# Attention with every TensorE matmul of a full chunk on 64 rows: value products as two couples of key halves, head and modulation products by row halves in two banks

## The chip, the cores and the metric

The kernel runs on the 8 cores of one Trainium2 chip, one sample of the batch on each core, with the same program and no exchange between them. The metric is the device time of one execution in microseconds (us), that of the slowest core. Lower is better.

## The reference

Two layers of a diffusion backbone over 2048 latent tokens and 256 context tokens per sample, width 1024. What matters here is the attention inside each layer, and the vectors that modulate the next layer:

```python
def token_mixers(z, k, v, q_gain, ...):
    q = rmsnorm(z[..., OFF_Q:OFF_K].reshape(b, n, N_HEADS, HEAD_DIM), q_gain)   # 8 heads of 64
    if rope is not None:
        q, k = apply_rope(q, cos, sin), apply_rope(k, cos, sin)
    if ctx_kv is not None:                    # latent queries read latent and context keys
        k = jnp.concatenate([k, ctx_kv[0]], axis=1)
        v = jnp.concatenate([v, ctx_kv[1]], axis=1)
    o_attn = attend_blocked(q, k, v) @ w_br_attn
    ...

# attend_blocked: 2 key/value heads, 4 query heads on each
    s = jnp.einsum("bqkgd,bskd->bkgqs", qq, k).astype(jnp.float32) * scale
    p = jax.nn.softmax(s, axis=-1).astype(v.dtype)
    return jnp.einsum("bkgqs,bskd->bqkgd", p, v)

def adaln(cvec, w_mod, b_mod):                # for latent and context, once per layer
    return (jax.nn.silu(cvec) @ w_mod + b_mod).reshape(cvec.shape[0], 6, D_MODEL)
```

Three other mixers (short convolution, Fourier, pooling), gates, an output projection and a gated feed-forward part follow in each layer. They are not touched.

## The kernel before

Everything stays in SBUF, features on the partitions and tokens along the free axis. There are five token tiles: tile 0 is the context (256 tokens), tiles 1 to 4 the latent tokens (512 each). Each engine runs one program of its own in strict order; a helper keeps the semaphores, so `at(name)` is the event that something was made and `free(name)` that it was used up. Every TensorE matmul is issued by the helper at L732; the profile shows them all under that line and tells them apart by their tiles.

**A chunk** is one token tile (`ti`) of one head couple `j` (two query heads, `hh` 0 and 1, one on partitions 0 to 63 and one on 64 to 127). `chunks_of(l)` gives 16 chunks of latent queries, each against 18 key tiles of 128 keys, and in layer 0 four short chunks of context queries against two key tiles. **A pair** is one key tile of a chunk, for both heads. For a pair TensorE makes two score matmuls (64 rows of contraction each, one on either half of the rows, into two banks); ScalarE takes one Exp over both banks (L1246) into one of three buffers in `mreg`; TensorE makes two value matmuls (128 keys of contraction, `VA` as weights) that add up in banks 4 and 5. Scores use banks 0 and 1 or 2 and 3 in turn and run two pairs ahead of the values. `VA` holds for each key tile the values of head 0, a block of ones and the values of head 1, so that a product gives the numerator on one half of the partitions and the denominator on the other.

**Beside the pairs** of a chunk `beside(ci, ki)` gives TensorE other work, by the number `ki` of the pair: one step of the next head's query projection in each of pairs 0 to 7 (`q_proj`, bank 6), that head's rotation and sum of squares at pair 10 (`q_rot`, `q_ss`, banks 6 and 7), and from pair 12 on the modulation products of layer 1 (`mod_steps`, two blocks of 16 matmuls in each of chunks 0 to 11 of layer 0). In chunks 12 to 14 of layer 0 a context head (`side_head`) is projected too.

**The other engines, per chunk.** VectorE's order is: the quotient of the chunk before (two copies of banks 4 and 5, L1523; two copies of the denominators; reciprocal, L1530; two products, L1534 the last); then the next head, `q_copy` (copy out of the bank, L1488; scaling by the gain, L1490) and `q_turn` (rotary products L1502 and L1504, final product L1507); then the two additions of each modulation block (L1332). GpSimd squares the head's copy (`q_square`, L1713) and adds the rotary products (L1686); its queue also issues the loads of the weights ring (L1673). ScalarE runs the Exps in order, with the head's reciprocal root (Ln L1120 and Exp L1123, by `q_rstd`) behind the Exp of pair 11. The next chunk's first scores, given out at pair 16, need the finished head.

Of the kernel before, what the change touches and what calls it, by code (L numbers as in the profile page):

```python
# [10 lines left out]
ALU = mybir.AluOpType  # L11
# [491 lines left out]
def build_once(first):  # L503
# [24 lines left out]
    with contextlib.ExitStack() as es:  # L528
# [183 lines left out]
        def tensor_program(e):  # L712
# [128 lines left out]
            for l in range(DEPTH):  # L841
# [120 lines left out]
                def q_proj(h, ks, b):  # L962
                    _, _, j, ti = h
                    wn = ("win", l, 6 + j // 2)
                    w = ring8(wn)
                    if ks[0] == 0:
                        claim("qp", h, b=b)
                        pe.wait_ge(at(*wn), at("hT", l, 0, ti, 7))
                    ins = mm(bank("qp", h)[:, 0:CW[ti]], [(w[:, k, (j % 2) * 128:(j % 2 + 1) * 128], hT[:, k, cols(ti)]) for k in ks],
                             ks[0] == 0, ks[-1] == 7)  # L970
                    if ks[-1] == 7:
                        ins.then_inc(*up(acc_done, ("qp", h), frees=[wn] if h == last_head(l, j // 2) else []))

# [15 lines left out]
                q_proj(h, range(8), 6)  # L989
# [3 lines left out]
                def beside(ci, ki):  # L993

                    if len(chunks_l[ci][2]) == 2:
                        return
                    h = next_head(l, ci)
                    if h and ki < 8:
                        q_proj(h, [ki], 6)
                    if h and ki == 10:  # L1000
                        if h[3]:
                            q_rot(h, 6)
                        q_ss(h, 7)
                    if ci and ki == 3 and side_head(l, ci - 1):
                        q_ss(side_head(l, ci - 1), 7)
                    h = side_head(l, ci)
                    if h and 13 <= ki < 17:
                        q_proj(h, [2 * ki - 26, 2 * ki - 25], 7)
                    if mods_in(l, ci) and ki >= 12:
                        blk = mods_in(l, ci)[(ki - 12) // 3]  # L1010
                        n = (ki - 12) % 3
                        if n == 0:
                            claim("md", l + 1, blk, b=7 - blk % 2)
                            pe.wait_ge(at("scb"), at("wmod", l + 1, blk))
                        mod_steps(l + 1, blk, [range(0, 6), range(6, 11), range(11, 16)][n])

                scores(l, 0)
                scores(l, 1)
                for pi, (ci, ki) in enumerate(pairs_of_l):
                    beside(ci, ki)  # L1020
                    if pi + 2 < len(pairs_of_l):
                        scores(l, pi + 2)
                    ti, j, kts = chunks_l[ci]
                    kt = kts[ki]
                    first_, last_ = ki == 0, ki == len(kts) - 1
                    W = CW[ti]
                    p = mh2_at(("p", l, pi))
                    for hh in range(2):
                        if first_:
                            claim("av", l, ci, hh, b=4 + hh)  # L1030
                        pe.wait_ge(at("p", l, pi), at("V", l, tile_of(kt)), at("ones", l))
                        ins = mm(banks[4 + hh][:, 0:W], [(VA[:, kt, hh * 64:hh * 64 + 128], p[:, hh, 0:W])], first_, last_)
                    ins.then_inc(*up(acc_done, *([("av", l, ci)] if last_ else []), frees=[("p", l, pi)]))
# [70 lines left out]
        def scalar_program(e):  # L1104
# [70 lines left out]
            for l in range(DEPTH):  # L1175
# [149 lines left out]
        def vector_program(e):  # L1325
# [101 lines left out]
            for l in range(DEPTH):  # L1427
# [56 lines left out]
                def q_copy(h):  # L1484
# [3 lines left out]
                    e.tensor_copy(qc, bank("qp", h)[:, 0:W]).then_inc(*up(head_done, ("qc", h), frees=[("qp", h)]))  # L1488
# [48 lines left out]
                q_copy(("q", l, 0, 1))  # L1537
                q_turn(("q", l, 0, 1))
                for ci in range(len(chunks_l)):
# [9 lines left out]
                    for blk in mods_in(l, ci):  # L1549
                        mod_block(l + 1, blk)  # L1550
# [366 lines left out]
```

## Time and profile before

| | us |
|---|---|
| time, median of 3 runs | 2985.15 (2976.7 to 2986.77) |
| profiled execution, slowest core (core 3), first to last instruction | 2978.3 |
| fastest core of it | 2966.2 |
| TensorE busy in it | 2702.6 |
| VectorE, ScalarE, GpSimd busy | 1832.0, 1467.3, 469.5 |
| layer 0 attention, in the span | about 300 to 645 |
| layer 1 attention, in the span | about 1780 to 2100 |

The profile is one execution on the slowest core. "Busy" is the time in which at least one instruction of an engine runs; a matmul that follows another overlaps its end, so the distance of their starts counts, not their length. The three runs are device times, the span is counted from the first to the last instruction on one core.

### The profile page before, as it was taken

To read this page: it belongs to the slowest core of one execution; us is meant where nothing else is said; L and a number is where in the kernel's file an instruction comes from. 1 tells how busy PE (TensorE), PEld (TensorE's weight loads), DVE (VectorE), ACT (ScalarE), POOL (GpSimd) and SP (SyncE) were. 2 spreads that over 40 slices of the span, in tenths; PEclk is the share of its full clock that TensorE was granted. 3 is DMA by queue.
4 is the path that set the end of the run, shared out by engine and by line. 5 is a ranking of instruction groups with operands and counts; after the bars stand their busy time and mean duration, and the time that the engine had idled before them with its cause. 6 is when DMAs were issued, how large, how long until landed. Compare 5 with 4: busy or idle time off the path is not lost.

```text
span 2978.3 us, 44258 instructions; the slowest of 8 cores (2966.2 to 2978.3 us)
## 1 busy us (share of the span) xinstructions
PE 2702.6 (91%) x14156; PEld 1225.3 (41%) x14156; DVE 1832.0 (62%) x2473; ACT 1467.3 (49%) x2128; POOL 469.5 (16%) x507
## 2 busy tenths in 40 slices
PE   4669899989999989999986789999999999999996
PEld 3336233225455445554543352222444433444443
DVE  0513455555446679888897234555445568888897
ACT  5614899952222653332227349999322265333235
POOL 0100111123443310000000001111343330000000
PEclk8779999989999999999998899999999999999998
DMA  9451233021121031220210310000221203122202
GB/s 215 90 126 33 51 54 53 15 40 29 35 45 27 9 62 31 42 37 15 36 30 15 87 19 9 4 4 15 45 45 26 45 16 59 20 43 43 43 15 114
DMA packets 44158, 129.86 MB, mean 44 GB/s; under 512 B 4384, under 2 KB 5536, under 8 KB 43936
## 3 DMA queue, kind: packets, MB, share of 16 engines
q0 software_dynamic: 31264, 94.52, 18.5%
q1 hardware_dynamic: 12672, 32.50, 3.4%
q8 instruction: 124, 2.03, 0.3%
q14 instruction: 98, 0.80, 0.1%
HBM read 213.12 MB, written 8.39 MB: 74 GB/s over the span
## 4 chain that ended last, share of the span: by engine, by line
PE 81%; ACT 6%; DMA 5%; DVE 4%; issue 3%; POOL 0%; DVEq 0%; ACTq 0%; SPq 0%; POOLq 0%
PE ps L732 80%; DMA big<-x 2%; ACT mreg L1246 2%; DMA mreg<-dftl 2%; DVE tf L1523 1%; DMA ring<-wmod 1%; ACT hT L1137 1%; ACT hT L1116 1%; ACT hT L1263 1%; PE ps L820 0%; ACT mreg L1116 0%; ACT L1120 0%; PE ps L1090 0%; DVE KTt L1637 0%; DMA out<-hT 0%
## 5 line engine op out<-in xcount | busy, mean ns | idle before, releaser
L732 PE MATMUL ps<-hT,ring 128*128 128x512 bf16 (+1 forms) x6416 | 1447.4, 371 | 23.9 <-ACT hT L1263 7.8
L732 PEld LDWEIGHTS ps<-hT,ring 128*128 128x128 bf16 x6416 | 630.1, 99 | 720.8 <-issue 57.9
L1246 ACT ACTIVATE mreg<-ps 128x1024 bf16<-128x1024 f32 (+1 forms) x584 | 561.6, 1025 | 56.9 <-PE ps L732 47.3
L1256 ACT ACTIVATE tb<-ps 128x512 bf16<-128x512 f32 (+1 forms) x288 | 164.4, 573 | 484.5 <-PE ps L732 472.3
L1149 ACT ACTIVATE pbuf<-ps 128x512 bf16<-128x512 f32 (+1 forms) x396 | 218.5, 570 | 356.4 <-PE ps L732 272.2
L732 PE MATMUL ps<-mreg,VA 128*128 128x512 bf16 (+1 forms) x1168 | 359.2, 385 | 32.6 <-DVE tf L1523 32.3
L1412 DVE SCALAR_TENSOR_TENSOR latT<-ps,vecs,latT 128x512 f32<-128x512 f32 x384 | 281.5, 746 | 83.3 <-PE ps L732 82.9
L1569 DVE TENSOR_TENSOR tf<-ps,tb 128x512 f32<-128x512 f32 (+1 forms) x216 | 142.8, 661 | 281.3 <-ACT tb L1256 115.3
L732 PE MATMUL ps<-big,KTt 64*128 64x512 bf16 (+1 forms) x1168 | 228.9, 387 | 35.6 <-ACT mreg L1246 27.6
L732 PE MATMUL ps<-big,mreg 128*128 128x512 bf16 (+1 forms) x864 | 228.2, 373 | 23.6 <-DVE big L1643 23.1
L1742 POOL TENSOR_TENSOR rs<-rs,tf 128x512 f32<-128x512 f32 (+1 forms) x144 | 173.5, 1205 | 385.7 <-DVE tf L1569 384.9
L1286 ACT ACTIVATE big<-big 128x1280 bf16<-128x1280 bf16 (+1 forms) x88 | 97.8, 1112 | 262.3 <-DVE big L1637 262.1
L732 PE MATMUL ps<-big,VA 128*128 128x512 bf16 (+1 forms) x720 | 197.0, 366 | 0.2 <-DVE big L1643 0.2
L1560 DVE SCALAR_TENSOR_TENSOR latT<-ps,vecs,latT 128x512 f32<-128x512 f32 x256 | 171.8, 742 | 0.2 <-PE ps L732 0.2
L732 PEld LDWEIGHTS ps<-big,KTt 64*128 64x128 bf16 x1168 | 59.4, 93 | 250.2 <-issue 248.9
L732 PE MATMUL ps<-big,cbt 128*128 128x512 bf16 (+1 forms) x608 | 160.5, 368 | 0.0
L732 PEld LDWEIGHTS ps<-mreg,VA 128*128 128x128 bf16 x1168 | 69.1, 97 | 176.1 <-issue 175.6
L732 PEld LDWEIGHTS ps<-big,mreg 128*128 128x128 bf16 x864 | 85.0, 99 | 119.1 <-issue 28.9
L1149 ACT ACTIVATE big<-ps 128x512 bf16<-128x512 f32 (+3 forms) x145 | 72.0, 536 | 116.0 <-PE ps L732 78.0
L1632 DVE SCALAR_TENSOR_TENSOR big<-pbuf,smalls_sb,big 128x1281 bf16<-128x1281 bf16 (+1 forms) x88 | 118.8, 1350 | 7.7
L1632 DVE SCALAR_TENSOR_TENSOR KTt<-pbuf,smalls_sb,KTt 128x1281 bf16<-128x1281 bf16 (+1 forms) x88 | 118.6, 1348 | 4.6
L1637 DVE SCALAR_TENSOR_TENSOR KTt<-pbuf,smalls_sb,KTt 128x1281 bf16<-128x1281 bf16 (+1 forms) x88 | 118.8, 1350 | 3.7
(119 smaller groups left out, 2544.5 us busy)
## 6 DMA issues: line engine op xcount, KB each, us to landing
ring<-wmod POOLq DMA_DIRECT2D x48, 512.0 KB, 5.4
ring<-win POOLq DMA_DIRECT2D x48, 512.0 KB, 7.2
ring<-wup POOLq DMA_DIRECT2D x44, 512.0 KB, 5.3
big<-x SPq DMA_DIRECT2D x4, 2048.0 KB, 21.0
mreg<-dftl SPq DMA_DIRECT2D x32, 256.0 KB, 3.0
out<-hT SPq DMA_DIRECT2D x4, 2048.0 KB, 7.6
mreg<-wdn POOLq DMA_DIRECT2D x24, 256.0 KB, 6.8
cbt<-wbr POOLq DMA_DIRECT2D x16, 320.0 KB, 8.3
```

The source lines that it names most:

```text
L732: ins = e.matmul(out, a, b, start=start and i == 0, stop=stop and i == n - 1)
L1116: e.activation(out=sq_at(n, W), in_=resid(ti, k), func=AF.Square).then_inc(*up(sq_done, n))
L1149: e.activation(out=out, in_=in_, func=AF.Identity, **kw).then_inc(*up(evac_done, name, frees=[pname]))
L1246: e.activation(out=mh2_at(n)[:, :, 0:W], in_=ps[:, b0:b0 + 2, 0:W], func=AF.Exp, scale=0.125).then_inc(*up(exp_done, n, frees=[("s", l, pi ...
L1256: e.activation(out=tb_at(n, CW[ti]), in_=bank("g", l, c, ti, i)[:, 0:CW[ti]], func=AF.Sigmoid).then_inc(*up(gate_done, n, frees=[("g", l, ...
L1286: e.activation(out=hid(j)[:, c], in_=hid(j)[:, c], func=AF.Silu).then_inc(*up(silu_done, ("sl", l, j, p)))
L1412: e.scalar_tensor_tensor(r, bank("dp", l, g, ti, dch)[:, 0:CW[ti]], vecs[:, l, 0 if ti else 1, 5, dch:dch + 1], r, ALU.mult, ALU.add).then ...
L1560: e.scalar_tensor_tensor(r, bank("ob", l, c, ti, dch)[:, 0:CW[ti]], vecs[:, l, s, 2, dch:dch + 1], r, ALU.mult, ALU.add).then_inc(*up(res_ ...
L1569: e.tensor_tensor(out, bank("bo", l, c, ti, i)[:, 0:W], tb_at(("gt", l, c, ti, i), W), ALU.mult).then_inc(*up(mul_done, ("gb", l, c, ti, i ...
L1632: e.scalar_tensor_tensor(dst[:, a1:b], u[:, a1 - 1:b - 1], smalls[:, o:o + 1], dst[:, a1:b], ALU.mult, ALU.add).then_inc(*up(conv_done, (" ...
L1637: e.scalar_tensor_tensor(dst[:, z0:b - 1], u[:, z0 + 1:b], smalls[:, o + 2:o + 3], dst[:, z0:b - 1], ALU.mult, ALU.add).then_inc(*up(conv_ ...
L1742: e.tensor_tensor(acc, acc, t2, ALU.add).then_inc(*up(sum_done, ("ga", l, c, ti, i), frees=[("t2", l, c, ti, i)]))
```

## The change

In the 18-pair chunks of both layers every matmul contracts over 64 rows, and matmuls on the lower and the upper half of the rows come in couples that write different banks.

- *Values* (`values_rows`): for each pair two couples. Couple `z` = 0 takes one head on keys 0 to 63 and the other on keys 64 to 127; couple `z` = 1 swaps the halves, after waiting for an event (`half`) that couple 0 raises. Between the two stand the scores of the pair two ahead and whatever else the pair has. The scores now follow the first value couple instead of standing ahead of both value matmuls. In pairs 0 and 1 of a chunk, scores f + 2 and f + 3 (f is the chunk's first pair) stand ahead of the first values. Pairs 0 and 1 of a chunk that makes no next head, and the last two pairs of layer 1's last chunk, keep the two whole matmuls (`values_whole`).
- *Next head* (`q_proj_rows`, `q_ss_rot_rows`): the projection as 8 couples, the row halves in banks 6 and 7; steps 0 to 4 at the very start of the chunk, 5 to 7 in pairs 0 to 2. Sums and rotation as two couples, in pairs 7 and 8 (before: whole, at pair 10). ScalarE's `q_rstd` follows the Exp of pair 9 (before: 11).
- *Context head*: projected in pairs 10 to 13, its sum in pairs 16 and 17, its `q_rstd` behind the first Exp of the next chunk.
- *Modulation* (`mods_rows`): 32 couples of 2-column matmuls over pairs 11 to 17, both blocks in one bank couple.
- *VectorE*: `q_copy` gets an addition of the second bank behind the copy; the four modulation additions become two wider ones, the second dependent on the first, after the second block.

The diff, cut to its core:

```diff
+                def q_proj_rows(h, ks):
+                    ...
+                    if ks[0] == 0:
+                        claim("qp", h, b=6)
+                        claim("qp2", h, b=7)
+                        pe.wait_ge(at(*wn), at("hT", l, 0, ti, 7))
+                    for k in ks:
+                        for z in range(2):
+                            rows = slice(z * 64, (z + 1) * 64)
+                            ins = mm(banks[6 + z][:, 0:CW[ti]], [(w[rows, k, (j % 2) * 128:(j % 2 + 1) * 128], hT[rows, k, cols(ti)])],
+                                     k == 0, k == 7)
+                    ...
+                def q_ss_rot_rows(h, z):
+                    W = CW[h[3]]
+                    lo, hi = slice(0, 64), slice(64, 128)
+                    rot = h[3] > 0
+                    if z == 0:
+                        claim("hss", h, b=7)
+                        pe.wait_ge(at("hsq", h))
+                        ins = mm(bank("hss", h)[:, 0:W], [(cbt[lo, CB_BONES:CB_BONES + 128], tb_at(("hsq", h), W)[lo])], True, False)
+                        if rot:
+                            claim("hrot", h, b=6)
+                            pe.wait_ge(at("y", h))
+                            mm(bank("hrot", h)[:, 0:W], [(cbt[hi, CB_ROT:CB_ROT + 128], tb_at(("y", h), W)[hi])], True, False).then_inc(
+                                *up(acc_done, ("half", h)))
+                        ...
+                    else:
+                        pe.wait_ge(at("half", h))
+                        ...
-                def beside(ci, ki):
-                    ...
+                def mods_rows(ci, steps):
+                    ...
+                        for z in range(2):
+                            rows = slice(z * 64, (z + 1) * 64)
+                            ins = mm(banks[6 + z][:, c:c + 2], [(w[rows, k, half * 128:(half + 1) * 128], scb[rows, k, :])], k == 0, k == 7)
+                    ...
+                def values_rows(ci, ki, z):
+                    ...
+                    if z == 0:
+                        value_start(ci, ki)
+                    else:
+                        first_rows[0] = 1 - first_rows[0]
+                        pe.wait_ge(at("half", l, pi))
+                    for q in range(2):
+                        hh = first_rows[0] if q == 0 else 1 - first_rows[0]
+                        rows = slice(q * 64, (q + 1) * 64)
+                        ins = mm(banks[4 + hh][:, 0:W], [(VA[rows, kts[ki], hh * 64:hh * 64 + 128], p[rows, hh, 0:W])],
+                                 ki == 0 and z == 0, last_ and z == 1)
+                    ...
+                def fill(ci, ki, side):
+                    if side and 10 <= ki < 14:
+                        q_proj_rows(side, [2 * ki - 20, 2 * ki - 19])
+                    if side and ki in (16, 17):
+                        q_ss_rot_rows(side, ki - 16)
+                    if mods_in(l, ci) and ki >= 11:
+                        mods_rows(ci, split_over(list(range(32)), 7)[ki - 11])
...
+                    for ki in range(18):
+                        if ki == 0:
+                            scores(l, f + 2)
+                            if h:
+                                q_proj_rows(h, range(5))
+                            scores(l, f + 3)
+                        if (h or ki > 1) and f + max(ki, 2) + 2 < npairs:
+                            values_rows(ci, ki, 0)
+                            if ki > 1:
+                                scores(l, f + ki + 2)
+                            if h and ki < 3:
+                                q_proj_rows(h, [5 + ki])
+                            if h and ki in (7, 8):
+                                q_ss_rot_rows(h, ki - 7)
+                            fill(ci, ki, side)
+                            values_rows(ci, ki, 1)
+                        else:
+                            values_whole(ci, ki)
+                            fill(ci, ki, side)
...
-                    if ci and ki == 4 and side_head(l, ci - 1):
+                    if ki == 9 and next_head(l, ci):
+                        q_rstd(next_head(l, ci))
+                    if ci and ki == 0 and side_head(l, ci - 1):
                         q_rstd(side_head(l, ci - 1))
-                    if ki == 11 and next_head(l, ci):
-                        q_rstd(next_head(l, ci))
...
+                    if halves:
+                        dve.wait_ge(at("qc1", h))
+                        e.tensor_tensor(qc, bank("qp2", h)[:, 0:W], qc, ALU.add).then_inc(*up(head_done, ("qc", h), frees=[("qp2", h)]))
...
-                    for blk in mods_in(l, ci):
-                        mod_block(l + 1, blk)
+                    if mods_in(l, ci):
+                        ...
+                        dve.wait_ge(at("md", l + 1, blks[1]))
+                        e.tensor_tensor(out, upper, bias, ALU.add).then_inc(
+                            *up(vec_done, ("mod1", l + 1, blks[0]), frees=[("md", l + 1, blks[0])]))
+                        dve.wait_ge(at("mod1", l + 1, blks[0]))
+                        e.tensor_tensor(out, lower, out, ALU.add).then_inc(
+                            *up(vec_done, *[("mod", l + 1, blk) for blk in blks], frees=[("md2", l + 1, blks[0])]))
```

## Rows read from the trace of the kernel before

**Rows 1.** The page: span, TensorE's share, and the modulation weights' load.

```profile
span 2978.3 us, 44258 instructions; the slowest of 8 cores (2966.2 to 2978.3 us)
...
PE 2702.6 (91%) x14156; PEld 1225.3 (41%) x14156; DVE 1832.0 (62%) x2473; ACT 1467.3 (49%) x2128; POOL 469.5 (16%) x507
...
ring<-wmod POOLq DMA_DIRECT2D x48, 512.0 KB, 5.4
```

**Rows 2.** Windows, one chunk each: length, each engine's busy time, granted clock, DMA.

```profile
344.80:364.92 20.12, 18.65 (x117) 6.46 (x116) 11.59 (x17) 18.71 (x21) 3.42 (x5) 1.00 0.36 66
...
566.35:586.90 20.55, 18.98 (x92) 5.69 (x91) 11.89 (x16) 19.22 (x23) 3.29 (x3) 1.00 0.01 1
...
607.44:626.55 19.11, 17.07 (x84) 4.89 (x83) 8.48 (x12) 17.98 (x23) 1.80 (x3) 1.00 0.30 55
...
1821.10:1840.93 19.83, 18.14 (x85) 4.89 (x84) 10.69 (x12) 18.47 (x21) 2.55 (x2) 1.00 0.04 14
```

**Rows 3.** Timeline of TensorE in one chunk: start, length, what.

```profile
352.90 0.38 PE L732 MATMUL ps<-hT,ring 128*128 128x512 bf16 x1
353.21 0.39 PE L732 MATMUL ps<-big,KTt 64*128 64x512 bf16 x2
353.54 0.60 PE L732 MATMUL ps<-mreg,VA 128*128 128x512 bf16 x2
354.07 0.39 PE L732 MATMUL ps<-big,KTt 64*128 64x512 bf16 x2
```

**Rows 4.** Timeline of ScalarE, three stretches.

```profile
353.70 1.02 ACT L1246 ACTIVATE mreg<-ps 128x1024 bf16<-128x1024 f32 x1
...
356.50 0.69 ACT L1120 ACTIVATE rs<-ps,epsc 128x512 f32<-128x512 f32 x1
...
357.82 1.92 ACT L1246 ACTIVATE mreg<-ps 128x1024 bf16<-128x1024 f32 x2
...
575.48 2.85 ACT L1246 ACTIVATE mreg<-ps 128x1024 bf16<-128x1024 f32 x3
```

**Rows 5.** Timeline of VectorE across the same chunk.

```profile
343.88 0.34 DVE L1332 TENSOR_SCALAR modT<-ps,smalls_sb 128x2 f32<-128x2 f32 x2 [2.57 <-PE ps L732]
344.80 1.29 DVE L1523 COPY tf<-ps 128x512 f32<-128x512 f32 x2 [0.58 <-PE ps L732]
...
351.27 0.69 DVE L1534 TENSOR_TENSOR big<-tf,rs 64x512 bf16<-64x512 f32 x1
353.45 0.69 DVE L1488 COPY tf<-ps 128x512 f32<-128x512 f32 x1 [1.50 <-PE ps L732]
354.25 1.36 DVE L1490 TENSOR_SCALAR tb<-tf,smalls_sb 128x512 bf16<-128x512 f32 x1
```

**Rows 6.** Timeline of GpSimd in the same chunk.

```profile
354.30 1.03 POOL L1713 TENSOR_TENSOR tb<-tf 128x512 bf16<-128x512 f32 x1 [9.46 <-DVE tf L1488]
```

**Rows 7.** Timeline: the stage's start, and TensorE's modulation matmuls.

```profile
300.93 0.38 PEld L732 LDWEIGHTS ps<-big,KTt 64*128 64x128 bf16 x4 [3.48 <-issue]
300.96 1.13 PE L732 MATMUL ps<-big,KTt 64*128 64x512 bf16 x4 [3.19 <-DVE big L1507]
301.76 1.02 ACT L1246 ACTIVATE mreg<-ps 128x1024 bf16<-128x1024 f32 x1 [2.49 <-PE ps L732]
...
302.94 0.61 PE L732 MATMUL ps<-big,KTt 64*128 64x512 bf16 x2 [0.30 <-ACT mreg L1246]
...
341.55 0.29 PE L732 MATMUL ps<-scb,ring 128*128 128x2 bf16 x6
...
343.50 0.27 PE L732 MATMUL ps<-scb,ring 128*128 128x2 bf16 x5
```

**Rows 8.** Timeline of TensorE behind two idle stretches.

```profile
1077.88 1.89 PE L732 MATMUL ps<-hT,ring 128*128 128x512 bf16 x8 [2.29 <-ACT hT L1263]
...
1769.88 3.15 PE L732 MATMUL ps<-hT,ring 128*128 128x512 bf16 x7 [2.42 <-ACT pbuf L1149]
```

**Rows 9.** Window behind the second of them, columns as in rows 2.

```profile
1770.00:1774.00 4.00, 3.31 (x8) 0.91 (x6) 0.51 (x1) 0.78 (x2) 0.00 (x0) 0.62 0.00 0
```

More of the change, by code:

```diff
@@ L960, in tensor_program, with q_proj @@
                                 *up(acc_done, ("pq", l, ch, ti), ("bdpm-read", l)))
-                def q_proj(h, ks, b):
+                def q_proj(h, b):
+                    _, _, j, ti = h
+                    wn = ("win", l, 6 + j // 2)
+                    w = ring8(wn)
+                    claim("qp", h, b=b)
+                    pe.wait_ge(at(*wn), at("hT", l, 0, ti, 7))
+                    mm(bank("qp", h)[:, 0:CW[ti]], [(w[:, k, (j % 2) * 128:(j % 2 + 1) * 128], hT[:, k, cols(ti)]) for k in range(8)]).then_inc(
+                        *up(acc_done, ("qp", h), frees=[wn] if h == last_head(l, j // 2) else []))
+                def q_proj_rows(h, ks):
                     _, _, j, ti = h
@@ L988, in tensor_program @@
                 h = ("q", l, 0, 1)
-                q_proj(h, range(8), 6)
+                q_proj(h, 6)
                 q_rot(h, 5)
                 q_ss(h, 7)
-                def beside(ci, ki):
[L995 to L1015, printed above, removed]
@@ new lines, in mods_rows @@
+                def mods_rows(ci, steps):
+                    blks = mods_in(l, ci)
+                    if steps[0] == 0:
+                        claim("md", l + 1, blks[0], b=6)
+                        claim("md2", l + 1, blks[0], b=7)
+                    for n in steps:
+                        blk, half, k = blks[n // 16], n % 16 // 8, n % 8
+                        pe.wait_ge(at("scb"), at("wmod", l + 1, blk))
+                        w = ring8(("wmod", l + 1, blk))
+                        c = n // 8 * 2
+                        for z in range(2):
+                            rows = slice(z * 64, (z + 1) * 64)
+                            ins = mm(banks[6 + z][:, c:c + 2], [(w[rows, k, half * 128:(half + 1) * 128], scb[rows, k, :])], k == 0, k == 7)
+                        if n % 16 == 15:
+                            ins.then_inc(*up(acc_done, ("md", l + 1, blk), frees=[("wmod", l + 1, blk)]))
@@ new lines, in tensor_program, with value_start @@
+                first_rows = [0]
+                def value_start(ci, ki):
+                    if ki == 0:
+                        for hh in range(2):
+                            claim("av", l, ci, hh, b=4 + hh)
+                    pi = first_pair[ci] + ki
+                    pe.wait_ge(at("p", l, pi), at("V", l, tile_of(chunks_l[ci][2][ki])), at("ones", l))
+                def values_rows(ci, ki, z):
+                    ti, j, kts = chunks_l[ci]
+                    pi = first_pair[ci] + ki
+                    p = mh2_at(("p", l, pi))
+                    W, last_ = CW[ti], ki == len(kts) - 1
+                    if z == 0:
[8 more added lines that the diff above has]
+                                 ki == 0 and z == 0, last_ and z == 1)
+                    if z == 0:
+                        ins.then_inc(*up(acc_done, ("half", l, pi)))
+                    else:
+                        ins.then_inc(*up(acc_done, *([("av", l, ci)] if last_ else []), frees=[("p", l, pi)]))
@@ new lines, in values_whole @@
+                def values_whole(ci, ki):
+                    ti, j, kts = chunks_l[ci]
+                    pi = first_pair[ci] + ki
+                    p = mh2_at(("p", l, pi))
+                    W, last_ = CW[ti], ki == len(kts) - 1
+                    value_start(ci, ki)
+                    for hh in range(2):
+                        ins = mm(banks[4 + hh][:, 0:W], [(VA[:, kts[ki], hh * 64:hh * 64 + 128], p[:, hh, 0:W])], ki == 0, last_)
+                    ins.then_inc(*up(acc_done, *([("av", l, ci)] if last_ else []), frees=[("p", l, pi)]))
@@ new lines, in fill @@
+                def fill(ci, ki, side):
[5 more added lines that the diff above has]
+                        mods_rows(ci, split_over(list(range(32)), 7)[ki - 11])
+                first_pair = [pairs_of_l.index((ci, 0)) for ci in range(len(chunks_l))]
+                npairs = len(pairs_of_l)
@@ L1017, in tensor_program @@
                 scores(l, 0)
                 scores(l, 1)
[L1019 to L1033, printed above, removed]
+                for ci, (ti, j, kts) in enumerate(chunks_l):
+                    f = first_pair[ci]
+                    h, side = next_head(l, ci), side_head(l, ci)
+                    if len(kts) == 2:
+                        for ki in range(2):
+                            if f + ki + 2 < npairs:
+                                scores(l, f + ki + 2)
+                            values_whole(ci, ki)
+                        continue
+                    for ki in range(18):
+                        if ki == 0:
+                            scores(l, f + 2)
[5 more added lines that the diff above has]
+                            if ki > 1:
+                                scores(l, f + ki + 2)
+                            if h and ki < 3:
[4 more added lines that the diff above has]
+                            values_rows(ci, ki, 1)
+                        else:
+                            values_whole(ci, ki)
+                            fill(ci, ki, side)
```

21 lines of the change are left out of this document (15 added, 6 removed).

## The prediction

> **What bounds the kernel now.** I read the page first, for where the time lies: TensorE is busy 91% of a span of 2978.3 us [rows 1]. That is a mean over unlike stages. The change touches only the attention stages, so I next cut those chunk by chunk. A full chunk (512 queries of two heads against 18 key tiles, one "pair" per key tile) takes 20.12 us in layer 0 beside modulation work, 20.55 beside a context head, 19.84 in layer 1; in it TensorE is busy 18.7 us and ScalarE 18.7 [rows 2]. Neither has much room, so the third look was at what sets one pair.
>
> On TensorE, a pair without other work takes 0.86 us from scores to scores: 0.33 from the scores to the values, 0.53 from the values to the next scores [rows 3]. A matmul is 0.38 long and two end within 0.60, so each streams in 0.22; the two 64-row scores run at once and count as one. Three times 0.22 leaves about 0.2 us per pair in the two changes of row mode. On ScalarE three Exps back to back take 2.85 us and one 1.02, so they follow each other every 0.91 [rows 4]. A plain pair is thus already paced by ScalarE; only those with a projection matmul beside them are paced by TensorE. 18 Exps and the 1.32 us of the head's Ln and Exp (356.50 to 357.82) [rows 4] make 17.7 us of each chunk.
>
> The fourth look was at the other chain through a chunk, the one that makes the next query head on VectorE [rows 5]. Call T the start of the two numerator copies (344.80), right after the previous chunk's last value matmul. The quotient holds VectorE until 351.96, T + 7.16. Only then come the head's copy (353.45; it waits for the last projection step, given out over pairs 0 to 7), its scaling, and the square on GpSimd (354.30, 1.03 long) [rows 6]. TensorE takes the sums and the rotation beside pair 10, and ScalarE's Ln follows at 356.50, T + 11.70, behind the Exp of pair 11. Six Exps remain. So far this chain fits under the pairs.
>
> **The change part by part.**
>
> *Values.* Two whole matmuls become two couples of concurrent 64-row ones: 2 x 0.22 us, as now, and the 0.2 us of mode changes goes. The second couple writes the banks with the row halves swapped, so it waits until the first has ended: 0.39 (its length) and 0.15 from an event to the matmul that waits for it (the Exp at 301.76 ends at 302.78, the scores start at 302.94) [rows 7], 0.54 after the first couple's start. The scores (0.22) stand between, so 0.10 stays open in a pair without fill, and a pair costs TensorE 0.22 + 0.54 = 0.76 us. ScalarE's 0.91 hides that. Queued behind this wait are the second couple and the whole next pair, and through its scores ScalarE.
>
> The page TensorEngine Tiling (Array Packing) of the Trainium skill says, under Tiling Modes (Key Properties), that a change of tiling mode drains TensorE; the 0.2 us agree. By that rule alone 18 x 0.2 us would come off each of some 30 chunks, about 108 us, an estimate; the sum here is made from rows.
>
> *Order in a pair.* Now scores come first; then, the first value couple stands ahead of them. From the end of one Exp to the earliest start of the Exp two later: 0.15 + 0.22 (value couple) + 0.39 (scores) + 0.10 (scores end at 353.60, Exp at 353.70 [rows 3, 4]) = 0.86 us. With the Exp's own 1.02 that is 1.88 for two pairs: 0.94 a pair, not 0.91.
>
> *Head projection.* 8 matmuls become 8 couples of the same 0.22; steps 0 to 4 move ahead of the chunk's first value, where TensorE has to wait for the numerator copies anyway. It ends by about T + 3 instead of T + 8.6. VectorE gains only up to T + 7.16, where the quotient lets it go.
>
> *Head chain.* The two banks need an add behind the copy. From the copy to the instruction that depends on it is 0.80 us (353.45 to 354.25) [rows 5]; the add reads a bank of the same shape, and I price it the same (bounds 0.69, the copy itself, and 1.36, the longest head step). So: copy at T + 7.24, add at 8.04, scaling at 8.84, square 8.89 to 9.92, scaling (1.36) to 10.20. The first half of sums and rotation now stands in TensorE's order at pair 7, where the pairs bring TensorE at about T + 8. It waits until 10.20 + 0.15 = T + 10.35. Behind it stand the second value couple of pair 7, the first of pair 8, the scores of pair 10 and only then the second half: 3 x 0.22, some 0.1 for staggering, then 0.39 and 0.10. Ln starts at **T + 11.6**. That is where it starts now. But it stands behind the Exp of pair 9 instead of 11, so **eight** Exps come after it instead of six, and ScalarE idles some 2 us ahead of it.
>
> *To the end of the chunk.* 11.6 + 1.32 = 12.92; seven steps of 0.94: 19.50; the last Exp: 20.52; then 0.15, the wait for the swapped couple 0.54, its 0.39, and 0.11 to VectorE (modulation matmuls end at 343.77, VectorE starts at 343.88 [rows 5, 7]): **21.7 us** from T to T.
>
> *Modulation.* 32 matmuls of two columns become 64. They come every 0.02 to 0.025 us (six in 0.29, five in 0.27) [rows 7]: at most 0.25 in each of the last seven pairs, and 0.65 + 0.25 stays under 0.94. But the last group now ends beside pair 17, and its two dependent adds (0.35 for two now [rows 5], some 0.5 when the second waits) stand ahead of the numerator copies: + 0.3, **22.0 us**. Bounds: 0 if the copies' wait covers them, + 1.6 if each of the 64 costs a whole 0.025 more for its load.
>
> *Moved normalizations, weights, claims.* The modulation blocks are used up within the same last pairs as now and wanted eleven pairs later; that hides a landing of 5.4 us [rows 1], which would be the price uncovered. A head's two banks are read long before the next claim. Taken at nothing.
>
> *Sum.* Layer 0: chunks 1 to 11, 11 x (22.0 - 20.12) = 20.7. Chunks 12 to 14 have a context head's turn (some 0.4) in VectorE's order: 3 x (22.1 - 20.55) = 4.7. Chunk 15 (19.11) makes a head half as wide, its four steps 2.0 shorter together: 20.1, + 1.0. Layer 1: chunks 1 to 14, 14 x (21.7 - 19.84) = 26.0; chunk 15 makes no head: 0. Chunk 0 of each layer has no quotient ahead of its head, so no stall; its start at the slow clock gains and loses alike: 0 (bounds - 1 and + 1.5 each). Together + 52 us: a span of 3031. The runs' median is 6.9 us above the profile's span, hence **3038 us**. With 0.91 a pair and the cheap add a chunk is 0.4 shorter, with the dear add 0.5 longer: 3026 to 3053 for this case alone.
>
> **Rivals.**
>
> *The head is in time and ScalarE paces (faster).* Place: VectorE's steps ahead of pair 7. It decides if the squares are there by T + 8, 2 us sooner. Then Ln starts at T + 9.3 and a chunk takes 19.4 or 19.7, 0.4 less than now: 2973 us. Were the idle at the chunk's head hidden too, ScalarE's 17.7 and 1.0 for the wait on the numerator copies would be left: 2948. For it: the mode changes do go. Against: VectorE runs the quotient first, nothing in the change shortens its 7.16 us, and three dependent steps follow. 10% for faster, 5% for something within 0.3%.
>
> *The clock falls in the stall.* TensorE would idle about 1.7 us per chunk. After an idle of 2.29 us matmuls came every 0.22 (eight in 1.89), after one of 2.42 every 0.42 (seven in 3.15) [rows 8], in a stretch with a granted clock of 0.62 [rows 9], so mostly at the lower level of 1.2 GHz. For it: the rest of the chunk is less dense than now. Against: 1.7 is below both. Price: the four couples between stall and Ln cost 0.2 more each and the next pairs some 0.3 in all, 1.1 us a chunk, 29 chunks: 3070. 15%.
>
> *64-row weights do not load under 64-row matmuls.* At the start of the stage four loads start within 0.28 us (0.38 less 0.10) while the first of four score matmuls, over 0.5 long, still runs, and all four end in 1.13 [rows 7]; that speaks against it, but is one place, at the low clock. Price: 0.1 us a couple, four couples ahead of Ln and seven pairs behind it at 0.1 each: 1.1 a chunk, 3070. 10%. The page TensorE: Matmul & The Clock Gate of the Trainium skill (Part 3, what overlaps and what doesn't) has a load overlap running matmuls only where the row groups differ, and by that each couple would pay its loads.
>
> **How the numbers follow.** The likeliest case has 60%: 3038. About 0.3% (9 us) is what a measurement of this kernel can tell from no change. Slower by more: 60 + 15 + 10 = 85%; the same 5%; faster 10%. The range leaves out the faster and the same case and takes in the two dear rivals with some spread of their own: 3008 to 3085.
>
> **What would show it.** Right: T to T near 21.7 in layer 1 and 22.0 in layer 0; an idle of some 2 us before Ln on ScalarE and of 1.7 on TensorE at the sums, ended by GpSimd or VectorE; Ln near T + 11.6 with eight Exps behind it; 0.91 to 0.94 between Exps. Wrong: Ln before T + 10, sums that wait for nothing at pair 7, couples further apart than 0.22, or matmuls of double length behind the stall.

## The result and the profile after

The changed kernel is slower: 3065.47 us median of 4 runs against 2985.96 for the kernel before on the same chip, a ratio of 1.0256 (95% interval 1.0222 to 1.0289). Ratios here leave out executions in which the cores of one die ran at a visibly lower clock than those of the other; some medians contain them, here one of 3187.62. The profiled execution spans 3059.2 us, 80.9 more than that of before [rows 1]. Forecast were 3038, within 3008 to 3085: the side was right and the range holds the time, but the likeliest case is 27 us short, and the time lies nearer to the 3070 of two rivals.

The page after, first part:

```profile
span 3059.2 us, 48625 instructions; the slowest of 8 cores (3048.6 to 3059.2 us)
...
PE 2725.2 (89%) x16020; PEld 1289.7 (42%) x16020; DVE 1852.6 (61%) x2483; ACT 1462.7 (48%) x2128; POOL 468.7 (15%) x507
```

Windows after, one chunk each from T to T (columns as in rows 2):

```profile
323.62:345.58 21.96, 18.30 (x194) 8.10 (x192) 12.02 (x16) 18.38 (x21) 3.42 (x5) 1.00 0.26 47
345.58:368.85 23.27, 20.23 (x194) 8.66 (x192) 12.02 (x15) 18.60 (x21) 3.41 (x4) 0.85 0.30 60
...
1839.54:1861.41 21.87, 18.15 (x130) 6.43 (x129) 11.39 (x13) 18.26 (x21) 2.29 (x2) 1.00 0.00 1
1861.41:1884.77 23.36, 19.91 (x130) 7.38 (x130) 11.39 (x14) 18.51 (x21) 2.55 (x2) 0.85 0.04 12
```

Two kinds of chunk stand here. With a granted clock of 1.00 a chunk takes 21.96 in layer 0 and 21.87 in layer 1, for 20.12 and 19.84 before [rows 2]. With 0.85 it takes 23.3; most of the others with a fall have 0.92 or 0.93 and take 22.5 to 23.3. Of the 28 chunks that make a whole head behind a quotient, six stay near 22 and 22 are over 22.5.

VectorE after, the chunk that starts at T = 345.58; it answers to rows 5:

```profile
345.58 1.29 DVE L1621 COPY tf<-ps 128x512 f32<-128x512 f32 x2
...
352.05 0.69 DVE L1632 TENSOR_TENSOR big<-tf,rs 64x512 bf16<-64x512 f32 x1
352.77 0.69 DVE L1582 COPY tf<-ps 128x512 f32<-128x512 f32 x1
353.56 0.69 DVE L1586 TENSOR_TENSOR tf<-ps,tf 128x512 f32<-128x512 f32 x1
354.36 1.36 DVE L1588 TENSOR_SCALAR tb<-tf,smalls_sb 128x512 bf16<-128x512 f32 x1
```

The copy no longer waits for TensorE: it follows the quotient at T + 7.19, the add at 7.98, the scaling at 8.78. TensorE after, in the same chunk (beside rows 3):

```profile
345.72 1.26 PE L732 MATMUL ps<-hT,ring 64*128 64x512 bf16 x10
...
350.94 0.77 PE L732 MATMUL ps<-mreg,VA 64*128 64x512 bf16 x4
351.53 0.39 PE L732 MATMUL ps<-big,KTt 64*128 64x512 bf16 x2
351.86 0.81 PE L732 MATMUL ps<-mreg,VA 64*128 64x512 bf16 x4
352.49 0.39 PE L732 MATMUL ps<-big,KTt 64*128 64x512 bf16 x2
352.81 0.77 PE L732 MATMUL ps<-mreg,VA 64*128 64x512 bf16 x4
353.40 0.39 PE L732 MATMUL ps<-big,KTt 64*128 64x512 bf16 x2
355.59 0.66 PE L732 MATMUL ps<-tb,cbt 64*128 64x512 bf16 x2 [1.79 <-POOL tb L1821]
...
356.64 0.47 PE L732 MATMUL ps<-tb,cbt 64*128 64x512 bf16 x2
...
357.48 0.81 PE L732 MATMUL ps<-big,KTt 64*128 64x512 bf16 x2
...
360.53 1.08 PE L732 MATMUL ps<-mreg,VA 64*128 64x512 bf16 x4
...
367.06 0.28 PE L732 MATMUL ps<-scb,ring 64*128 64x2 bf16 x10
```

Each row of four value matmuls is the swapped couple of one pair and the first couple of the next. From scores to scores it is 0.96 and 0.91 (351.53, 352.49, 353.40). The scores of pair 9 at 353.40 are the last thing before the stall; the sums at 355.59 wait 1.79 us for the squares from GpSimd. Two us on, matmuls are 0.58 to 0.8 long instead of 0.39. ScalarE after (beside rows 4):

```profile
349.23 5.69 ACT L1340 ACTIVATE mreg<-ps 128x1024 bf16<-128x1024 f32 x6 [0.16 <-PE ps L732]
357.26 0.69 ACT L1214 ACTIVATE rs<-ps,epsc 128x512 f32<-128x512 f32 x1 [2.35 <-PE ps L732]
358.04 0.63 ACT L1217 ACTIVATE rs<-rs 128x512 f32<-128x512 f32 x1
358.58 1.92 ACT L1340 ACTIVATE mreg<-ps 128x1024 bf16<-128x1024 f32 x2
```

Ln stands at T + 11.68, after an idle of 2.35; behind it come the eight Exps of pairs 10 to 17. Six Exps in 5.69 us, each 1.02 long, are (5.69 - 1.02) / 5 = 0.93 apart. The granted clock behind the stall, in this chunk (first two windows) and in one that keeps it (last):

```profile
355.60:359.60 4.00, 3.11 (x18) 1.40 (x18) 1.51 (x3) 2.25 (x4) 1.26 (x1) 0.69 0.11 38
359.60:363.60 4.00, 3.87 (x36) 1.78 (x38) 0.69 (x1) 3.02 (x4) 0.00 (x0) 0.50 0.10 33
...
401.80:405.80 4.00, 2.48 (x18) 1.32 (x18) 1.64 (x4) 2.24 (x4) 1.27 (x1) 1.00 0.00 0
```

So TensorE runs at the lower level of 1.2 GHz (0.50) for nearly 7 us behind the stall in the first, and at 2.4 GHz throughout in the second.

**A second wait.** About four us behind the sums TensorE waits again, while ScalarE makes Ln and its Exp; in the chunk that starts at T = 368.85:

```profile
383.01 0.39 PE L732 MATMUL ps<-mreg,VA 64*128 64x512 bf16 x2 [1.65 <-ACT mreg L1340]
...
385.27 0.66 PE L732 MATMUL ps<-big,KTt 64*128 64x512 bf16 x2
```

The same wait was 0.77 to 0.90 us in most chunks before. Here the clock holds through the stall at the sums and falls behind this second wait. Of the 22 chunks with a fall, 14 have it at T + 9.8 to 11.7, in or just behind the stall at the sums, and eight only at T + 15.0 to 15.9, behind the second wait. In eight of the 14 Ln is late as well, at T + 12.4 to 13.0; in 17 of the 28 chunks it stands at T + 11.7 to 11.9.

**Where the 81 us are.** From the first T to the last of each layer, chunks 1 to 15 of layer 0 grew from 301.86 to 340.24 us (+ 38.4), chunks 1 to 14 of layer 1 from 278.04 to 320.14 (+ 42.1): 80.5 together. With every chunk at the length it has while the clock stays up, this would be 11 x 1.83 + 4.9 + 1.3 + 14 x 2.03 = 54.7; the remaining 25.8 go with the 22 falls, some 1.2 each. (The 2.03 rests on the one chunk of layer 1 that keeps the clock.)

### The profile page after: what moved, and what is told of

The parts are those of the page before. It is cut to its first block, busy times and chain, and to the rows that moved or that the text cites. A ratio compares the mean times of both kernels' runs of the same rounds, so it can differ in the third digit from the quotient of the medians.

```text
span 3059.2 us, 48625 instructions; the slowest of 8 cores (3048.6 to 3059.2 us)
## 1 busy us (share of the span) xinstructions
PE 2725.2 (89%) x16020; PEld 1289.7 (42%) x16020; DVE 1852.6 (61%) x2483; ACT 1462.7 (48%) x2128; POOL 468.7 (15%) x507
## 4 chain that ended last, share of the span: by engine, by line
PE 73%; DVE 9%; ACT 7%; DMA 4%; issue 4%; POOL 2%; DVEq 0%; ACTq 0%; SPq 0%; POOLq 0%
PE ps L732 72%; DVE rs L1628 3%; ACT mreg L1340 2%; DMA big<-x 2%; DMA mreg<-dftl 1%; DMA ring<-wmod 1%; DVE tf L1621 1%; POOL tb L1821 1%; ACT rs L1214 1%; DVE big L1632 1%; ACT hT L1210 1%; DVE tf L1582 1%; ACT hT L1231 1%; DVE tf L1586 1%; ACT hT L1357 1%
## 5 line engine op out<-in xcount | busy, mean ns | idle before, releaser
L732 PE MATMUL ps<-hT,ring 128*128 128x512 bf16 (+2 forms) x6688 | 1424.7, 370 | 26.2 <-ACT hT L1357 8.7
L732 PEld LDWEIGHTS ps<-hT,ring 128*128 128x128 bf16 (+1 forms) x6688 | 631.5, 98 | 711.0 <-issue 54.8
L1340 ACT ACTIVATE mreg<-ps 128x1024 bf16<-128x1024 f32 (+1 forms) x584 | 554.4, 1014 | 66.6 <-PE ps L732 66.0
L732 PE MATMUL ps<-mreg,VA 64*128 64x512 bf16 x2312 | 450.0, 405 | 62.2 <-ACT mreg L1340 44.0
L732 PEld LDWEIGHTS ps<-mreg,VA 64*128 64x128 bf16 x2312 | 143.2, 95 | 343.1 <-issue 336.3
L732 PE MATMUL ps<-big,KTt 64*128 64x512 bf16 (+1 forms) x1168 | 250.5, 403 | 10.0 <-DVE big L1605 6.3
L1621 DVE COPY tf<-ps 128x512 f32<-128x512 f32 (+1 forms) x72 | 44.3, 657 | 141.1 <-PE ps L732 140.9
```

What stands on the lines that cost most here:

```text
L732: ins = e.matmul(out, a, b, start=start and i == 0, stop=stop and i == n - 1)
```

## The experiments

Two theories. Theory 1: the head chain on VectorE sets when Ln starts, and the two moved positions put two more Exps behind it; a fall of the clock in the stall comes on top. Theory 2: the 64-row couples themselves cost.

**Only the positions moved, in the kernel before.** Whole matmuls throughout.

```diff
-                    if h and ki == 10:
+                    if h and ki == 8:
...
-                    if ki == 11 and next_head(l, ci):
+                    if ki == 9 and next_head(l, ci):
```

> The kernel before, whole matmuls throughout, with only two positions changed: the sums and the rotation of the next head at pair 8 instead of 10, and its normalization on ScalarE behind the Exp of pair 9 instead of 11. Theory 1 (the head chain): the chain on VectorE sets when the Ln starts, T + 11.7 as before, and eight Exps follow it instead of six, so a chunk grows by 1.8 to 1.9 us to about 21.8 to 22.0 and ScalarE idles some 1.5 to 2 us ahead of Ln; 28 chunks, about + 52 us, some 3038 us, and up to 3070 us where the clock falls in the stall too. Theory 2 (the 64-row mode is what costs): moving the two positions alone changes nothing beyond 0.3%, 2977 to 2995 us.

The profiled execution of this run took 3031.75 us. A second run was made for an interval:

> The kernel before with the two positions moved (sums at pair 8, normalization behind the Exp of pair 9), once more for an interval: theory 1 has 3025 to 3035 us, a ratio of 1.015 to 1.02; theory 2 has a ratio within 0.3% of 1.

Measured: ratio 1.0175 (1.0128 to 1.0223). Two chunks of the first run, then its Ln:

```profile
342.63:364.65 22.02, 18.81 (x117) 6.49 (x116) 11.59 (x17) 18.83 (x21) 3.43 (x5) 1.00 0.33 61
1850.87:1872.41 21.54, 18.59 (x85) 4.96 (x84) 10.61 (x13) 18.60 (x21) 2.55 (x2) 1.00 0.05 13
```

```profile
1862.38 0.69 ACT L1120 ACTIVATE rs<-ps,epsc 128x512 f32<-128x512 f32 x1 [1.58 <-DVE tf L1502]
```

Without a single 64-row couple more, chunks grow by 1.90 and 1.70 us, and Ln still starts at T + 11.5 to 11.7, now after an idle of 1.58. Theory 2 can't give this. The clock stays at 1.00 in every chunk. In layer 1 TensorE's wait is split: the rotation comes before the sum, at 1860.96 after 0.75 of idle, and the sum at 1861.86 after 0.52. In chunks 1 to 11 of layer 0 it is one piece of 1.62 us, and the clock holds there too:

```profile
353.59 0.59 PE L732 MATMUL ps<-tb,cbt 128*128 128x512 bf16 x2 [1.62 <-DVE tb L1490]
...
1860.96 0.38 PE L732 MATMUL ps<-tb,cbt 128*128 128x512 bf16 x1 [0.75 <-DVE tb L1490]
1861.86 0.38 PE L732 MATMUL ps<-tb,cbt 128*128 128x512 bf16 x1 [0.52 <-POOL tb L1713]
```

So the positions alone give 1.75% of the changed kernel's 2.56%. The rest, some 0.8%, came only together with the 64-row couples, where the clock falls.

**Late sums: the positions back, the row mode kept.** The modulation and the context head also start one pair later; that part of the diff is not printed.

```diff
...
-                            if h and ki in (7, 8):
-                                q_ss_rot_rows(h, ki - 7)
+                            if h and ki in (9, 10):
+                                q_ss_rot_rows(h, ki - 9)
...
-                    if ki == 9 and next_head(l, ci):
+                    if ki == 11 and next_head(l, ci):
```

> The changed kernel with the sums and the rotation in pairs 9 and 10 instead of 7 and 8, the normalization behind the Exp of pair 11 instead of 9, modulation from pair 12 on instead of 11, the context head one pair later. All matmuls stay on 64 rows. Theory 1: six Exps follow the Ln again; TensorE waits about 0.4 us at the sums instead of 1.8, the clock stays up, T to T about 19.9 in layer 1 and 20.2 in layer 0, so about 2990 us, within 0.5% of the kernel before. Theory 2: the 64-row couples themselves cost, so most of the 80 us stays: 3040 us or more.

Measured: 2994.96 us, ratio 1.0050 (1.0023 to 1.0078). A layer 0 chunk and two of layer 1:

```profile
361.46:381.55 20.09, 18.23 (x194) 7.88 (x192) 12.01 (x15) 18.25 (x21) 3.41 (x5) 1.00 0.31 53
1848.13:1868.19 20.06, 18.00 (x130) 6.71 (x130) 11.32 (x13) 18.26 (x21) 2.55 (x2) 1.00 0.01 2
1868.19:1889.35 21.16, 18.88 (x130) 7.04 (x129) 11.39 (x14) 18.54 (x21) 2.54 (x2) 0.92 0.00 1
```

Four fifths of the loss are gone. Layer 1 has neither modulation nor a context head, and its chunks went from 21.87 to 20.06 by the two positions alone. What is left is 0.2 us per chunk in layer 1 (20.06 for 19.84) and six chunks, five of them in layer 1, in which the clock still falls. TensorE waits only 0.23 us at the sums in layer 1; these falls begin behind the second wait, 1.64 us. That the clock stays up was expected, and missed in these six.

**The stall filled with work.** Six couples that do nothing for the result ahead of the wait:

```diff
                         claim("hss", h, b=7)
+                        if rot:
+                            claim("hrot", h, b=6)
+                            for _ in range(6):
+                                for q in range(2):
+                                    rr = slice(q * 64, (q + 1) * 64)
+                                    mm(banks[7 - q][:, 0:W], [(cbt[rr, CB_BONES:CB_BONES + 128], hT[rr, 0, cols(h[3])])], True, True)
                         pe.wait_ge(at("hsq", h))
```

> The changed kernel with six additional couples of 64-row matmuls per chunk (into the two banks that the sums will overwrite) ahead of the wait at pair 7; they do no work for the result and fill about 1.3 of the 1.8 us that TensorE idles there. Theory 1 with the clock as its second half: the fall of the clock behind the stall costs 1.0 to 1.4 us in each of the 22 or so chunks that show it, so with TensorE kept busy all chunks take 21.9 to 22.0 us and the time falls by 25 to 30 us to about 3037 us; Ln stays at T + 11.7. Rival: the longer chunks come from the 64-row mode or from the modulation, not from the clock: then the time stays at 3065 us or rises.

Measured: 3046.43 us, ratio 1.0214 (1.0181 to 1.0246); its profiled execution is 14.7 us under that of the changed kernel. One chunk of each layer:

```profile
413.70:435.66 21.96, 19.46 (x206) 8.56 (x204) 12.02 (x16) 18.27 (x21) 3.42 (x5) 1.00 0.29 50
1879.19:1901.12 21.93, 19.46 (x142) 7.30 (x142) 11.31 (x13) 18.26 (x21) 2.55 (x2) 1.00 0.00 1
```

More work, less time: chunks over 22.5 us are down from 22 to six, and Ln stays at T + 11.7 to 12.2. TensorE's longest idle at the sums is down from 1.79 or 2.10 us to some 0.6, and the falls there are gone: none in 28 chunks for 14, and on all eight cores none in 224 for 116. The six falls left come behind the second wait, which is not filled, as in the chunk that starts at T = 1901.12:

```profile
1915.41 0.39 PE L732 MATMUL ps<-mreg,VA 64*128 64x512 bf16 x2 [1.64 <-ACT mreg L1345]
...
1916.71 0.66 PE L732 MATMUL ps<-big,KTt 64*128 64x512 bf16 x2
```

So the idle at the sums brings on the falls there. The size is half of what was expected, since six chunks still fall and some others are longer by parts of a microsecond.

**The chain made shorter.** The reciprocal of the denominators is left out, a copy in its place, so the quotient is not computed:

```diff
-                    e.reciprocal(den, den).then_inc(*up(quot_done, ("rec", l, ci)))
+                    e.tensor_copy(den, den).then_inc(*up(quot_done, ("rec", l, ci)))
```

> The changed kernel with the reciprocal of the softmax denominators left out (a copy in its place), so that the numerators are multiplied by the denominators instead of being divided by them; the quotient on VectorE gets about 2.7 us shorter and nothing else changes. Theory 1: the squares are there before pair 7, nothing waits, Ln starts about T + 9.4, T to T about 19.4 in layer 1 and 19.7 in layer 0, the clock stays up: about 2973 us, 0.4% under the kernel before. Theory 2 (the 64-row mode costs): VectorE's quotient is not on the path, the time stays within 10 us of 3065.

Measured: ratio 1.0022 (0.9989 to 1.0055), 2983.39 us in the profiled execution.

```profile
361.25:381.08 19.83, 17.98 (x194) 7.61 (x192) 9.09 (x16) 18.26 (x21) 3.42 (x5) 1.00 0.32 54
1816.72:1837.29 20.57, 18.75 (x130) 6.72 (x130) 8.46 (x13) 18.55 (x21) 2.55 (x2) 0.92 0.05 14
```

Shortening VectorE's quotient, and nothing on TensorE, takes nearly the whole loss away; Ln moves to T + 9.56. That is theory 1. It does not reach the 2973 us expected: a chunk with the clock up takes 19.8 in layer 0 and 19.7 in layer 1, 0.1 to 0.3 over the working, and in most chunks of layer 1 the clock falls although nothing waits for the head:

```profile
1828.75 0.39 PE L732 MATMUL ps<-mreg,VA 64*128 64x512 bf16 x2 [1.61 <-ACT mreg L1340]
1828.96 0.39 PE L732 MATMUL ps<-big,KTt 64*128 64x512 bf16 x2
1829.29 0.77 PE L732 MATMUL ps<-mreg,VA 64*128 64x512 bf16 x4
1829.88 0.61 PE L732 MATMUL ps<-big,KTt 64*128 64x512 bf16 x2
```

Here TensorE idles 1.61 us while ScalarE does the Ln and its Exp, and slows one pair later. This is the second wait again; 15 of the 28 chunks fall behind it, twelve of them in layer 1.

**Whole values, with late sums.** The value products back to whole matmuls behind the scores, in the kernel with late sums; what else the pair has follows them.

```diff
-                            values_rows(ci, ki, 0)
                             if ki > 1:
                                 scores(l, f + ki + 2)
+                            values_whole(ci, ki)
...
                             fill(ci, ki, side)
-                            values_rows(ci, ki, 1)
```

> The kernel with late sums (sums in pairs 9 and 10, normalization behind the Exp of pair 11, 2995 us) with the value products back to two whole matmuls behind the scores of the pair two ahead, as in the kernel before; the head and the modulation stay on row halves. Theory 1: the two value forms are worth the same here, since ScalarE paces the pairs: 0.91 a pair instead of 0.94 takes 0.3 us off a chunk, the mode changes cost TensorE 0.2 a pair that it has to spare, and TensorE is denser, so the clock does not fall: 2980 to 2990 us. If the couples of key halves did gain, this kernel would be slower than 2995 by as much, up to 3100 by the mode changes alone.

Measured: 3017.65 us, ratio 1.0108 (1.0066 to 1.0149): the expectation missed. In layer 1 a chunk takes 20.26 for 20.06, and Ln starts at T + 12.07 for 11.83. That much comes with the place of the sums: their second half now stands behind the whole values of its pair, 1.18 us behind the first half (1878.53 to 1879.71) for 0.89, a gap in which two changes of row mode lie as well. In layer 0 a chunk takes 21.21 for 20.09; Ln is 0.46 later there (T + 12.14 for 11.68), and the other 0.66, beside the modulation, was not taken apart. So this kernel doesn't tell what the couples are worth, and the question was put again below, with the head out of the way.

**The head as late as the pairs allow.**

```diff
...
-                    if mods_in(l, ci) and ki >= 11:
...
+                    if mods_in(l, ci) and ki >= 14:
...
-                                q_proj_rows(h, range(5))
+                                q_proj_rows(h, range(4))
...
-                            if h and ki in (7, 8):
-                                q_ss_rot_rows(h, ki - 7)
...
+                            if h and ki in (10, 11):
+                                q_ss_rot_rows(h, ki - 10)
...
-                    if ki == 9 and next_head(l, ci):
+                    if ki == 13 and next_head(l, ci):
```

> The changed kernel with the head moved as late as the pairs allow: sums and rotation in pairs 10 and 11, normalization behind the Exp of pair 13, modulation in pairs 14 to 17, the context head's projection in pair 14; and at the chunk's start four projection steps instead of five ahead of the first value, the rest one per pair in pairs 0 to 3, the scores of pair 4 given out in pair 1. Theory 1: neither TensorE nor ScalarE waits for the head any more; Ln near T + 12.7 without an idle, four Exps behind it; T to T 19.0 to 19.1 in layer 1 and 19.4 to 19.6 in layer 0; with the clock up 2965 to 2970 us, 0.5% under the kernel before; falls of the clock in a third of the chunks, as in the kernel with late sums, give 10 us back: 2975 to 2980. Theory 2 (64-row couples cost): 2995 us or more.

Measured: 2970.03 us, ratio 0.9968 (0.9935 to 1.0001). ScalarE in a chunk of layer 1 with T = 1832.83:

```profile
1835.30 10.57 ACT L1341 ACTIVATE mreg<-ps 128x1024 bf16<-128x1024 f32 x11 [0.93 <-PE ps L732]
1845.76 0.68 ACT L1215 ACTIVATE rs<-ps,epsc 128x512 f32<-128x512 f32 x1
1846.53 0.63 ACT L1218 ACTIVATE rs<-rs 128x512 f32<-128x512 f32 x1
1847.07 6.66 ACT L1341 ACTIVATE mreg<-ps 128x1024 bf16<-128x1024 f32 x7
```

Eleven Exps, Ln at T + 12.93 without an idle, and on: 19.52 us a chunk in layer 0 and 19.29 in layer 1, 0.6 under before. The clock is at 1.00 in every chunk, where falls in a third of them were allowed for; the second wait is 1.28 us. Layer 1 is 0.2 over the 19.0 to 19.1 expected. A variant that also puts chunks 12 to 14 of layer 0 right:

> The kernel with the head as late as the pairs allow (2970 us, ratio 0.997), where chunks 12 to 14 of layer 0, which also make a context head and took 20.5 to 21.4 us there, go back to sums in pairs 9 and 10, the normalization behind the Exp of pair 11 and the context projection spread over pairs 11 to 14. Theory 1: these three chunks take 20.6 to 20.9, some 1 to 1.5 us off together, all others as before: 2966 to 2970 us, a ratio of 0.995 to 0.997 to the kernel before.

Measured: ratio 0.9966 (0.9923 to 1.0010); those three chunks take 20.60, 20.93 and 20.91 for 20.46, 21.40 and 21.17, 0.6 us off together where 1 to 1.5 were expected. Both are as fast as the kernel before or some 0.3% faster; the intervals just touch 1.

**Whole values once more, with the head late.**

```diff
-                            values_rows(ci, ki, 0)
...
                             fill(ci, ki, side)
-                            values_rows(ci, ki, 1)
+                            values_whole(ci, ki)
```

> The kernel with the head as late as the pairs allow (2970 us), with the value products back to two whole matmuls, behind the scores and behind whatever else the pair has; the head and the modulation stay on row halves. This measures the couples of key halves by themselves with the head out of the way. Theory 1 (ScalarE paces the pairs): 0.91 a pair instead of 0.94 and no wait for the swapped couple take 0.3 to 0.6 us off a chunk, the mode changes, 0.2 us a pair, find TensorE with room except in pairs 0 to 3: 2960 to 2975 us. Rival (the mode changes were worth taking out): TensorE paces pairs 0 to 3 and the modulation pairs at 1.05 to 1.1 us, 0.5 us or more a chunk on, 2985 us or more.

Measured: ratio 1.0003 (0.9979 to 1.0026). One chunk of each layer, first with whole values, then (second fence) with couples of key halves:

```profile
361.50:381.39 19.89, 18.88 (x160) 5.81 (x160) 12.01 (x16) 18.63 (x21) 3.43 (x5) 1.00 0.31 54
1840.15:1859.43 19.28, 18.18 (x96) 4.84 (x94) 11.31 (x13) 18.21 (x21) 2.55 (x2) 1.00 0.00 1
```

```profile
1832.83:1852.12 19.29, 17.62 (x130) 6.33 (x128) 11.32 (x14) 18.14 (x21) 2.55 (x2) 1.00 0.01 2
497.47:516.99 19.52, 17.93 (x193) 7.43 (x192) 12.03 (x16) 18.16 (x21) 3.43 (x4) 1.00 0.37 69
```

In layer 1 the couples are worth nothing (19.28 and 19.29): TensorE is 0.56 us a chunk less busy with them, and the chunk is no shorter. Beside modulation they are worth 0.37 us, in the last pairs: the seven Exps behind Ln take 6.95 us with whole values and 6.58 with couples. Neither the 0.3 to 0.6 us that theory 1 took off a chunk nor the 0.5 us that the rival put on every chunk came, and the two ratios don't tell the kernels apart (0.9979 to 1.0026, and 0.9935 to 1.0001).

## Why the prediction was right in side and size of the chain, and short by the clock

- *Pair.* Forecast 0.94 between Exps, measured 0.93. The couple of key halves costs TensorE no more than planned, and its loads run under the matmuls: couples are 0.22 apart (346.79, 347.01, 347.23 in the same chunk). The rival of dear loads did not come: the five projection couples from 345.72, each with weights of its own on the same row halves, take 1.26 us, (1.26 - 0.39) / 4 = 0.22 apart, so the rule cited for this rival does not describe them. Nor did the 108 us estimated from the mode changes alone: with the head late, TensorE is 0.56 us a layer 1 chunk less busy without them, and the chunk no shorter.
- *Head chain.* Copy, add and scaling forecast at T + 7.24, 8.04 and 8.84, measured 7.19, 7.98 and 8.78; Ln forecast at 11.6, measured 11.68 (11.7 to 11.9 in most chunks); ScalarE's idle ahead of it some 2 us, measured 2.35. The run with the positions alone shows the mechanism, and the one without the reciprocal shows its place.
- *Chunk and sum, with the clock up.* 21.7 and 22.0 forecast, 21.87 and 21.96 measured; 52 us against the 54.7 worked out above. That 22.0 was met so closely is luck in part: layer 1 came out 0.17 over, and the modulation, priced at + 0.3, makes 0.09 between the layers.
- *The clock: the step that failed.* The prediction set TensorE's idle of 1.7 us at the sums (1.79 measured in layer 0, 2.10 in most of layer 1) beside the idles of 2.29 and 2.42 [rows 8], found it "below both", and gave the fall 15%. It came in 22 chunks, at 1.2 us each where 1.1 was priced for 29. What happened is the likeliest case with this rival on top, and the range holds the time because it took the rival in. Two things were wrong. First, the second wait, 1.65 us where the clock still holds, has no term in the prediction, and eight falls come behind it. Second, the length of one idle does not decide: a wait of 1.62 us between whole matmuls left the clock up in all 11 chunks that have it (positions moved); it fell behind one of 1.89 us between whole values in five chunks of 25 (whole values, late sums) and behind one of 1.61 us between couples in 15 of 28 (without the reciprocal); and six chunks of the changed kernel keep it with the same waits as the others. That the chunk is thinner, which the prediction named as what speaks for the fall, would fit this; no run isolates it. Of the price, 0.8 us was put ahead of Ln; only eight chunks have Ln late by that much, in the others the pairs behind Ln pay.
- *The head of the chunk.* Scores and projection steps were moved into TensorE's wait for the numerator copies. ScalarE idles 0.93 to 1.1 there all the same (0.96 before): the Exp of pair 3 needs the buffer of pair 0, whose values wait for the copies. In the chunk from 345.58 the copies end at 346.87, these values start at 347.01, and the Exp at 348.04, 0.10 behind their second couple.

The cause of the loss is shown for the chain. For the clock, filling the stall shows that the idle at the sums brings on the falls there, and accounts for more than half of the 25.8 us. That the second wait brings on the others is read from where they begin; it was not filled by itself. Which chunks fall and which don't was not settled.

## What to carry to other kernels

Before moving a step forward in a hand-written order, follow its inputs back to the engine that makes them: an earlier place in the consumer's queue is only a longer wait, and all work put behind it is late. Making TensorE 0.56 us a chunk less busy bought nothing in layer 1, where it was not the pace. Waits that the kernel with whole matmuls went through at full clock brought the clock down in many chunks with couples, so the waits that a change leaves on TensorE are worth listing one by one. Where a dependent chain has a fixed length, place it so that the pacing engine never meets it; here that was worth 3% between two kernels with the same matmuls (ratios 1.0256 and 0.9968; with the head, the modulation and one projection step moved too).

## What the runs showed of the hardware

- With 64-row couples on both row halves, waits of TensorE of 1.8 to 2.1 us at the sums and of 1.65 us behind them went with a fall of the granted clock from 1.00 to 0.50 in 22 of 28 chunks, for 3 to 7 us. With whole matmuls a wait of 1.62 us brought no fall in 11 chunks. Adding matmuls that compute nothing made the kernel faster by 0.4%.
- Couples of 64-row matmuls with fresh weights on the same row halves follow each other every 0.22 us at the full clock, as whole matmuls do.
- Ten 64-row matmuls of two columns, five couples, take 0.28 us, and five whole ones 0.27 [rows 7]: a couple of halves costs about as much as the whole.
